# Modulation weights first in the load queue, own K behind own Q, squares added on VectorE, five key slots: one layer of a hybrid decoder on eight cores

## The chip, the cores and the metric

The kernel runs on the eight cores of one Trainium2 chip, one program on each. The metric is the device time in microseconds of the slowest core. Engines are named as the profile names them: PE is TensorE, DVE is VectorE, ACT is ScalarE, POOL is GpSimd, SP is the engine that issues most loads.

## The reference

The layer takes a prompt of 1024 tokens and, per core, one sample of 8 tokens with a paged past of 4096. Cut to what matters:

```
mod = silu(c) @ w_ada + b_ada ;  shift, scale, gate = split(mod, 3)
h = rms_norm(x, norm_w) * (1 + scale) + shift
proj = h @ w_in          # qa, fa, ia, ga, za (HGRN2 group), qb, kb, vb, zb (attention group)
A: gated linear recurrence (qa, fa, ia), sigmoid gate ga, per-head rms_norm, * silu(za)
B: q, k = rms_norm(qb), rms_norm(kb) in halves of 64;  v = vb
   differential attention over the prompt, and for the sample over the 4096 cached keys
   and values of its pages plus its own 8; relative bias; per-head rms_norm, * silu(zb)
x_new = x + gate * (concat(A, B) @ w_out)
outputs: x_new, k and v of the new tokens, the recurrent states
```

## The kernel before

Each core has one tile of 128 prompt tokens and one sample of 8 tokens as its own (`hO`, 136 columns per 128 channels, `OS`), and the other 896 prompt tokens (`PRE`) in two parts: `xA`, the first 512 (`XA`), and `xB`, the other 384. Channels lie on partitions, so a sum of squares over the 1024 channels (`KT_N` = 8 tiles) is a product with a matrix of ones, accumulated in PSUM over the eight tiles. Keys and values of the attention group are needed for all 1024 tokens, Q only for the own ones.

The front (lines 503 to 509, 537 to 549): SP issues `par`, `x_own`, the constants, four loads of `x_first` (512 KB each), `rel` and `buckets` for the bias table, and then the sixteen 512 KB loads of `w_ada` (`N_ADA`) through a ring of four buffers (`raw`, `RAW` = 4; a load waits until the one four before it was used). TensorE takes the loads at line 1290, four products each. Between them it sums the squares of the own tokens (1297, after load 1), those of xA (1302, two after each of loads 2 to 5, from a ring of three squares that ScalarE makes at 713), and builds the bias table (1309, after loads 6 to 10). Then the modulation is copied, turned (1314) and becomes `amp` and `shf` (966 to 973). `h_own` (745, 979, 982) applies them to the own rows, k tiles 0 to 3 on VectorE and 4 to 7 on ScalarE.

Everything behind that is a list of steps, `STEPS`, written out by hand in `schedule()`, which every engine walks in the same order, doing its own part of each step and waiting on semaphores. The backbone is `UNITS`: products of 1024 channels into one PSUM bank each, three banks in turn. An "own" unit has 8 products of plain fp32 weights from `raw` with `hO` (1359); "tok" and "pre" units need 24 products, since h and the weights are each split into a rounded part and a rest (`hT[..., 0/1]`, `Wh`, `Wl`; 1378 to 1380 and 1386 to 1388; weights split at 739 and 1012). The order is own Q (4 units), V for the tiles 0 to 3 of xA in two halves (8 units), own K (4), V for the other tiles, mixed with the first "pre" K units, then the rest. The steps named by `put(unit, ...)` come behind that unit on every engine.

For xA the split h is made by three steps per channel tile k: `h_val` (992, after a multiplication by `rsx` at 964), `h_hi` on ScalarE (752), `h_lo` (1004). For xB: squares on ScalarE (727, ring of three), eight sums on TensorE (1398) behind the first V units, then 998, 755 and 1007. `qk_sum` (1393), `qk_norm` (686, 687, 1032, for Q also 16 small copies at 1044) normalise own Q and own K.

The sample's cached keys come by 16 indirect loads on the POOL queue (594) into `KV`, three slots (`KVR`), which first hold three weight tiles (`direct`); key n waits for transpose n - 3 (the first three for the split of the weight in their slot). The POOL queue further holds the table stores (630 to 634, behind x_second), a memset behind `rsx_ok`, memsets behind all sixteen `h_lo` (643, 644), then the later keys, the 16 value loads (609) and the bias loads and masks. `turn_keys` (1083) transposes two keys on VectorE, `score` (1425) multiplies them with Q, `add_bias` (1070) adds the bias and takes the maximum; `score(c)` needs both transposes of its chunk, and from c = 2 the bias addition of c - 2. After nine chunks `s_max` (807) takes exponentials, `s_turn` (1435 to 1441) transposes them, `s_value` (1459) multiplies with the values.

## Time and profile before

| | |
|---|---|
| median of 3 runs | 452.72 us (448.98 to 466.29) |
| the profiled execution's own time | 449.93 us |
| its span, slowest core (core 0) | 448.1 us |
| spans of the eight cores | 435.8 to 448.1 us |
| PE busy | 385.7 us, 86% of the span |
| DVE, ACT, POOL busy | 158.4, 144.1, 54.6 us |
| HBM read, written | 63.36, 2.72 MB |

The profile is of one execution, on its slowest core. The span runs from the first to the last instruction. A busy engine is one with an instruction in flight; the granted clock of TensorE is given as a share of 2.4 GHz and has two levels, 1.00 and 0.50. A row of the timeline gives start, duration, engine, line, operation, output and input with shape, the count of instructions merged in it, and in brackets how long the engine was idle before it and what ended that.

### The profile page before, as it was taken

The numbers are of one execution on the slowest core, as the hardware profiler recorded it, in microseconds if no ns is written. First come the engines' busy times: TensorE is split into PE (matmuls) and PEld (weight loads), VectorE is DVE, ScalarE is ACT, GpSimd is POOL, SyncE is SP. The second block draws the span as 40 slices with busy tenths as digits, with TensorE's granted clock in tenths as the row PEclk, the third lists the DMA queues.
The fourth block names the chain that finished last, engine by engine and source line by source line (L and its number), as shares of the span: only waits on it lengthen the run. The fifth ranks groups of instructions, "written<-read, shape, count | busy, mean of one in ns | idle before, by whom it ended". The sixth has DMA issues, their size and how long they took to land.

```text
span 448.1 us, 7488 instructions; the slowest of 8 cores (435.8 to 448.1 us)
## 1 busy us (share of the span) xinstructions
PE 385.7 (86%) x3188; PEld 324.2 (72%) x3188; DVE 158.4 (35%) x376; ACT 144.1 (32%) x270; POOL 54.6 (12%) x67
## 2 busy tenths in 40 slices
PE   0089769997697789989789899999999899999996
PEld 0032139896586568778367679998889799899995
DVE  0101448538457221115434252004374446303014
ACT  3113136544012222123324433125565743311110
POOL 0000004212332307430023000000000000000000
PEclk9999969999799969999789899999999989999999
DMA  7975799553785727655204055762316000030163
GB/s 156 222 259 170 245 300 353 214 162 116 260 273 151 236 94 226 246 167 151 72 13 118 1 188 171 233 209 96 140 48 189 0 1 1 2 123 1 35 178 118
DMA packets 21609, 66.57 MB, mean 149 GB/s; under 512 B 4538, under 2 KB 5595, under 8 KB 21543
## 3 DMA queue, kind: packets, MB, share of 16 engines
q1 hardware_dynamic: 15112, 44.91, 32.3%
q0 software_dynamic: 5824, 21.04, 14.4%
q8 instruction: 25, 0.41, 0.4%
q10 hardware_dynamic: 640, 0.15, 0.3%
q14 instruction: 8, 0.07, 0.0%
HBM read 63.36 MB, written 2.72 MB: 147 GB/s over the span
## 4 chain that ended last, share of the span: by engine, by line
PE 53%; ACT 3%; DVE 3%; DMA 3%; issue 1%; another core or an unknown queue 1%; POOL 1%; DVEq 0%; ACTq 0%
PE proj L1386 7%; PE proj L1359 7%; PE proj L1387 6%; PE proj L1388 6%; PE proj L1378 4%; PE proj L1380 4%; PE proj L1379 4%; PE work L1502 2%; PE proj L1330 2%; PE work L1523 2%; DMA region<-cache_v,idx 2%; PE work L1600 1%; DMA raw<-w_out 1%; PE work L1459 1%
## 5 line engine op out<-in xcount | busy, mean ns | idle before, releaser
L1378 PE MATMUL proj<-Wh,hT 128*128 128x256 f32 (+1 forms) x288 | 85.8, 298 | 1.5 <-DVE region L1139 1.2
L1380 PE MATMUL proj<-Wh,hT 128*128 128x256 f32 (+1 forms) x288 | 81.1, 281 | 0.1
L1379 PE MATMUL proj<-Wl,hT 128*128 128x256 f32 (+1 forms) x288 | 81.2, 282 | 0.0
L1386 PE MATMUL proj<-hT,Wh 128*128 128x344 f32 (+2 forms) x160 | 58.8, 368 | 1.2 <-DVE Wl L1012 1.2
L1387 PE MATMUL proj<-hT,Wh 128*128 128x344 f32 (+2 forms) x160 | 56.4, 352 | 0.0
L1388 PE MATMUL proj<-hT,Wl 128*128 128x344 f32 (+2 forms) x160 | 56.0, 350 | 0.0
L1359 PE MATMUL proj<-hO,raw 128*128 128x136 f32 x384 | 52.6, 300 | 3.6 <-ACT hO L745 3.6
L1378 PEld LDWEIGHTS proj<-Wh,hT 128*128 128x128 f32 (+1 forms) x288 | 51.6, 179 | 5.4 <-issue 1.4
L1359 PEld LDWEIGHTS proj<-hO,raw 128*128 128x128 f32 x384 | 50.7, 208 | 6.0 <-issue 5.7
L1379 PEld LDWEIGHTS proj<-Wl,hT 128*128 128x128 f32 (+1 forms) x288 | 51.6, 179 | 2.1 <-issue 0.5
L1380 PEld LDWEIGHTS proj<-Wh,hT 128*128 128x128 f32 (+1 forms) x288 | 51.4, 178 | 1.3 <-issue 0.4
L1290 PE MATMUL work<-raw,small 128*32 128x512 f32 x64 | 18.1, 711 | 26.8 <-DMA raw<-w_ada 26.8
L1386 PEld LDWEIGHTS proj<-hT,Wh 128*128 128x128 f32 x160 | 31.8, 199 | 9.4 <-issue 6.4
L779 ACT ACTIVATE region<-proj 128x256 f32<-128x256 f32 x32 | 12.2, 382 | 69.6 <-PE proj L1380 66.0
L1388 PEld LDWEIGHTS proj<-hT,Wl 128*128 128x128 f32 x160 | 31.6, 198 | 1.8
L1387 PEld LDWEIGHTS proj<-hT,Wh 128*128 128x128 f32 x160 | 31.6, 198 | 1.8 <-issue 0.2
L1290 PEld LDWEIGHTS work<-raw,small 128*32 128x32 f32 x64 | 2.4, 116 | 37.6 <-issue 30.1
L666 POOL DMA_DIRECT2D sp<-region x1 | 0.6, 574 | 198.4 <-DVE region L1269 198.4
L1083 DVE STREAM_TRANSPOSE region<-region 128x1024 uint32<-128x1024 uint32 x16 | 19.3, 1231 | 12.7 <-PE work L1425 7.4
L594 POOL DMA_INDIRECT region<-cache_k,idx x16 | 15.9, 993 | 42.4 <-DVE region L1083 32.3
L1425 PE MATMUL work<-region 128*32 128x128 f32 (+1 forms) x288 | 11.3, 298 | 10.7 <-DVE small L1070 5.5
L769 ACT ACTIVATE region<-proj 128x136 f32<-128x136 f32 x24 | 6.6, 278 | 39.6 <-PE proj L1359 39.5
(232 smaller groups left out, 532.9 us busy)
## 6 DMA issues: line engine op xcount, KB each, us to landing
raw<-w_in SPq DMA_DIRECT2D x37, 512.0 KB, 5.1
raw<-w_ada SPq DMA_DIRECT2D x24, 512.0 KB, 4.6
raw<-w_out SPq DMA_DIRECT2D x8, 384.0 KB, 5.7
region<-x_first SPq DMA_DIRECT2D x4, 512.0 KB, 13.7
region<-up_scratch POOLq DMA_DIRECT2D x4, 448.0 KB, 5.3
region<-w_in SPq DMA_DIRECT2D x3, 512.0 KB, 10.3
region<-x_second SPq DMA_DIRECT2D x4, 384.0 KB, 10.5
raw<-w_out SPq DMA_DIRECT2D x2, 512.0 KB, 4.9
```

Source lines behind the costliest of these rows:

```text
L594: pool.indirect_dma_start(out=flat(KV[:, n % KVR]), out_offset=None, in_=cache_k, in_offset=bass.IndirectOffsetOnAxis(ap=idx_k[:, n:n + 1] ...
L779: act_fn(V[:, part, cols], bank[:, 0:256], ACT.Copy).then_inc(s["v_ok"], 1)
L1083: nc.vector.transpose(KTs[:, (n % 2) * 2 * SEC:(n % 2 + 1) * 2 * SEC].bitcast(U32), KV[:, n % KVR, :, :].rearrange("p i d -> p (i d)").bit ...
L1290: ins = mm(W[32 * c:32 * c + 32, 2, :], silu_c[:, k, :], raw[:, l % RAW, (c % 2) * SEC:(c % 2 + 1) * SEC], start=(k == 0), stop=(k == KT_N ...
L1359: ins = mm(bank[:, 0:OS], w[:, k * P:(k + 1) * P], hO[:, k, :], start=(k == 0), stop=(k == KT_N - 1))
L1378: mm(out, hT[:, k, 0, tok], wh, start=(k == 0), stop=False)
L1379: mm(out, hT[:, k, 0, tok], wl, start=False, stop=False)
L1380: ins = mm(out, hT[:, k, 1, tok], wh, start=False, stop=(k == KT_N - 1))
L1386: mm(bank[:, 0:c1 - c0], wh, hT[:, k, 0, c0:c1], start=(k == 0), stop=False)
L1387: mm(bank[:, 0:c1 - c0], wh, hT[:, k, 1, c0:c1], start=False, stop=False)
L1388: ins = mm(bank[:, 0:c1 - c0], wl, hT[:, k, 0, c0:c1], start=False, stop=(k == KT_N - 1))
L1425: ins = mm(W[32 * m:32 * m + 32, c % 2, gr * P:gr * P + w], Q[:, j, :], keys[:, :, :, j, :], start=(db == 0), stop=(db == 1))
```

## The change

Loads: only `par` is ahead of w_ada. The constants and x_own come behind its second load, `rel` and `buckets` behind the sixth; x_first comes behind the weight of own Q unit 0, the two `direct` weights behind that of unit 3, x_second and the third `direct` weight behind the last own K weight, mask and sample bias behind the weight of split 4.

Order: own K follows own Q at once, then the V units. The squares of xA are made in the steps behind the own Q units, added into the first buffer on VectorE, and summed over channels by one product with ones; the same for xB behind the first two V units. So TensorE has 2 such products in place of 16. The sum of the own squares comes after load 5, the table products after loads 8 to 12. The affine step of xA takes `rsx` along: `(x * amp) * rsx` at `h_val`, the shift added in `h_hi` (as the bias of the ScalarE instruction) and in `h_lo`. `h_own` gives six tiles to VectorE and two to ScalarE, and TensorE waits for the latter only at tile 6. Keys have five slots (`KEYS`), two of them in room that the squares had; the wait for all `h_lo` in the POOL queue stands behind key 3. Scores and bias additions move to other units, and the steps of the exponentials and values one unit back.

```diff
+OWN_D = 6
+SQA, SQB = 2, 3
...
-    units = own(QB)
+    units = own(QB) + own(KB)
     units += [("tok", VB, g, t) for g in range(2) for t in range(4)]
-    units += own(KB)
...
-    vr, k0, z0 = kb + 4, first_unit(KB, "pre"), first_unit(ZA, "own")
+    vr, k0, z0 = va + 8, first_unit(KB, "pre"), first_unit(ZA, "own")
     pre = [i for i, u in enumerate(UNITS) if u[0] == "pre"]
-    before = [("h_own", 0), *value(0), ("split", 0), *value(1), ("h_lo", 0)]
-    put(q0, *value(2), ("h_lo", 1), *value(3), ("h_lo", 2), ("split", 1))
-    put(q0 + 1, *value(4), ("h_lo", 3), *value(5), ("h_lo", 4))
-    put(q0 + 2, *value(6), ("h_lo", 5), *value(7), ("h_lo", 6))
-    put(q0 + 3, ("h_lo", 7), ("qk_sq", 0))
-    put(va, ("qk_sum", 0), ("xb_sq", 0), ("xb_sq", 1))
-    put(va + 1, ("qk_norm", 0), ("xb_sum", 0), ("xb_sum", 1), ("xb_sq", 2), ("xb_sq", 3), ("split", 2))
-    put(va + 2, ("xb_sum", 2), ("xb_sum", 3), ("xb_sq", 4), ("xb_sq", 5), ("split", 3))
-    put(va + 3, ("xb_sum", 4), ("xb_sum", 5), ("xb_sq", 6), ("xb_sq", 7))
-    put(va + 4, ("xb_sum", 6), ("xb_sum", 7), ("xb_rs", 0), *value(KT_N))
+    before = [("h_own", 0)]
+    for n in range(4):
+        put(q0 + n, *(("xa_sq", k) for k in (2 * n, 2 * n + 1)), *(("xa_sum", k) for k in (2 * n, 2 * n + 1)))
+    put(q0 + 3, ("xa_rs", 0))
+    put(kb, *value(0))
+    put(kb + 1, *value(1), ("h_lo", 0), *value(2), ("h_lo", 1), ("split", 0))
+    put(kb + 2, *value(3), ("h_lo", 2), *value(4), ("h_lo", 3), ("split", 1))
+    put(kb + 3, *value(5), ("h_lo", 4), *value(6), ("h_lo", 5), *value(7), ("h_lo", 6), ("h_lo", 7), ("qk_sq", 0))
+    for k in range(KT_N):
+        put(va + k // 4, ("xb_sq", k), ("xb_sum", k))
+    put(va + 1, ("xb_rs", 0), ("qk_sum", 0), ("split", 2), *value(KT_N))
     for k in range(KT_N, 2 * KT_N):
-        u = va + 5 + (k - KT_N) // 2
+        u = va + 2 + (k - KT_N) // 2
         if k + 1 < 2 * KT_N:
             put(u, *value(k + 1))
         put(u, ("h_lo", k))
-    put(va + 6, ("h_split", 0))
-    put(kb + 3, ("qk_sq", 1))
-    put(vr, ("qk_sum", 1))
-    put(vr + 1, ("qk_norm", 1))
-
-    score_at = [kb + c for c in range(NCH + 1)]
-    put(va + 6, ("turn_keys", 0))
+        if k == KT_N + 1:
+            put(u, ("split", 3))
+    put(va + 3, ("qk_norm", 0), ("qk_sq", 1))
+    put(va + 4, ("qk_sum", 1), ("turn_keys", 0))
+    put(va + 5, ("h_split", 0))
+    put(va + 6, ("qk_norm", 1))
+
+    score_at = [va + 4, va + 5, va + 7, vr, vr + 1, vr + 2, vr + 3, vr + 4, vr + 5]
     for c in range(NCH + 1):
         u = score_at[c]
         put(u, ("score", c))
         put(u, ("turn_keys", c + 1))
         if c:
-            put(u, ("add_bias", c - 1))
+            put(max(u, va + 7), ("add_bias", c - 1))
     put(score_at[NCH], ("add_bias", NCH), ("s_max", 0))
-    for u, (turned, at) in enumerate(((vr + 5, k0), (k0 + 1, k0 + 2), (k0 + 3, k0 + 4), (k0 + 5, k0 + 6))):
+    for u, (turned, at) in enumerate(((k0, k0 + 1), (k0 + 2, k0 + 3), (k0 + 4, k0 + 5), (k0 + 5, k0 + 6))):
         put(turned, ("s_turn", 2 * u), ("s_turn", 2 * u + 1))
...
+    def sq_at(k, n):
+
+        return 0 if k == 0 else 1 + (k - 1) % (n - 1)
+
+    def key_slot(n):
+
+        if n % KEYS < KVR:
+            return flat(KV[:, n % KEYS])
+        at = (KEYS - 1 - n % KEYS) * DM
+        return region[:, at:at + DM]
...
-        sp.dma_start(hO[:, :, :], a["x_own"]).then_inc(xo_in, 16)
-        sp.dma_start(cst[:, :], a["constants"]).then_inc(cst_in, 16)
-        for k in range(0, KT_N, 2):
-            sp.dma_start(xA[:, k:k + 2, :], a["x_first"][:, k:k + 2, :]).then_inc(xa_in[k // 2], 16)
-        sp.dma_start(rel[0:33, :], a["rel"]).then_inc(hot_in, 16)
-        sp.dma_start(hot[0:33, :], a["buckets"]).then_inc(hot_in, 16)
...
+            if l == 1:
+                sp.dma_start(cst[:, :], a["constants"]).then_inc(cst_in, 16)
+                sp.dma_start(hO[:, :, :], a["x_own"]).then_inc(xo_in, 16)
+            if l == 5:
+                sp.dma_start(rel[0:33, :], a["rel"]).then_inc(hot_in, 16)
+                sp.dma_start(hot[0:33, :], a["buckets"]).then_inc(hot_in, 16)
         for l in range(N_ADA, N_LOADS):
             load(l)
-            if l == load_of("unit", 1):
+            if l == load_of("unit", 0):
+                for k in range(0, KT_N, 2):
+                    sp.dma_start(xA[:, k:k + 2, :], a["x_first"][:, k:k + 2, :]).then_inc(xa_in[k // 2], 16)
+            if l == load_of("unit", 3):
                 weights(direct[0], *HEAVY[0], direct_in[0])
                 weights(direct[1], *HEAVY[1], direct_in[1])
-            if l == load_of("unit", 3):
+            if l == load_of("unit", KB0 + 3):
 
                 sp.wait_ge(s["tab_t"], TCH)
                 for k in range(0, KT_N, 2):
                     sp.dma_start(xB[:, k:k + 2, :], a["x_second"][:, k:k + 2, :]).then_inc(xb_in[k // 2], 16)
                 weights(direct[2], *HEAVY[2], direct_in[2])
-            if l == load_of("unit", KB0 + 3):
+            if l == load_of("split", 4):
 
                 sp.dma_start(negm[:, :], a["masked"].partition_broadcast(P)).then_inc(negm_in, 16)
                 sp.wait_ge(tab_out, 16 * 9)
...
-            if n >= KVR:
-                pool.wait_ge(s["transposed"], n - KVR + 1)
-            else:
+            if n >= KEYS:
+                pool.wait_ge(s["transposed"], n - KEYS + 1)
+            elif n < KVR:
                 pool.wait_ge(s["split_ok"], n + 1)
-            pool.indirect_dma_start(out=flat(KV[:, n % KVR]), out_offset=None, in_=cache_k,
-                                    in_offset=bass.IndirectOffsetOnAxis(ap=idx_k[:, n:n + 1], axis=0)).then_inc(k_in[n % KVR], 16)
+            elif n == KVR:
+
+                pool.wait_ge(s["sq_used"], 2)
+            pool.indirect_dma_start(out=key_slot(n), out_offset=None, in_=cache_k,
+                                    in_offset=bass.IndirectOffsetOnAxis(ap=idx_k[:, n:n + 1], axis=0)).then_inc(k_in[n % KEYS], 16)
...
-        for n in range(KVR, KVR + 2):
-            keys(n)
+        keys(KVR)
 
         pool.wait_ge(s["h_lo"], 2 * KT_N)
         nc.gpsimd.memset(vx, 0.0)
         nc.gpsimd.memset(S[:, :, SUSE:SROW], 0.0).then_inc(s["szero"], 1)
-        for n in range(KVR + 2, 2 * NCH):
+        for n in range(KVR + 1, 2 * NCH):
...
+        def xa_sq(k):
+            act.wait_ge(xa_in[k // 2], 16)
+            if k >= SQA:
+                act.wait_ge(s["sq_added"], k - 1)
+            act_fn(sqa[sq_at(k, SQA)], xA[:, k, :], ACT.Square).then_inc(s["sq_ok"], 1)
+
+        def xa_rs(_):
+            act.wait_ge(s["sq_used"], 1)
+            rsqrt(rsx[:, 0:XA], W[:, 1, :], DM, s["rsx_ok"])
+
         def xb_sq(k):
             act.wait_ge(xb_in[k // 2], 16)
+            if k == 0:
+                act.wait_ge(s["sq_used"], 1)
             if k >= SQB:
-                act.wait_ge(s["sqb_used"], k - SQB + 1)
-            act_fn(sqb[k % SQB], xB[:, k, :], ACT.Square).then_inc(s["sqb_ok"], 1)
+                act.wait_ge(s["sq_added"], KT_N - 1 + k - 2)
+            act_fn(sqb[sq_at(k, SQB)], xB[:, k, :], ACT.Square).then_inc(s["sq_ok"], 1)
 
         def xb_rs(_):
-            act.wait_ge(s["sqb_used"], KT_N)
+            act.wait_ge(s["sq_used"], 2)
...
-                act_fn(hT[:, k, 0, 0:XA], xA[:, k, :], ACT.Copy).then_inc(s["h_hi"], 1)
+                act_fn(hT[:, k, 0, 0:XA], xA[:, k, :], ACT.Identity, bias=shf[:, k, 0:1]).then_inc(s["h_hi"], 1)
...
-            for k in range(4, KT_N):
+            for k in range(OWN_D, KT_N):
...
-        dve.wait_ge(s["rsx_ok"], 1)
-        for k in range(KT_N):
-            tt(xA[:, k, :], xA[:, k, :], rsx[:, 0:XA], ALU.mult)
...
-                ts(xA[:, k, :], xA[:, k, :], amp[:, k, 0:1], shf[:, k, 0:1], ALU.mult, ALU.add).then_inc(s["h_val"], 1)
+                if k == 0:
+                    dve.wait_ge(s["rsx_ok"], 1)
+                stt(xA[:, k, :], xA[:, k, :], amp[:, k, 0:1], rsx[:, 0:XA], ALU.mult, ALU.mult).then_inc(s["h_val"], 1)
...
-                tt(hT[:, k, 1, 0:XA], xA[:, k, :], hT[:, k, 0, 0:XA].bitcast(F32), ALU.subtract).then_inc(s["h_lo"], 1)
+                stt(hT[:, k, 1, 0:XA], xA[:, k, :], shf[:, k, 0:1], hT[:, k, 0, 0:XA].bitcast(F32),
+                    ALU.add, ALU.subtract).then_inc(s["h_lo"], 1)
...
+        def added(squares, k, part_):
+            if k:
+                dve.wait_ge(s["sq_ok"], KT_N * part_ + k + 1)
+                if k > 1:
+                    dve.wait_ge(s["sq_added"], (KT_N - 1) * part_ + k - 1)
+                tt(squares[0], squares[0], squares[sq_at(k, len(squares))], ALU.add).then_inc(s["sq_added"], 1)
...
-            if 2 <= l < 2 + KT_N // 2:
-                for k in (2 * (l - 2), 2 * (l - 2) + 1):
-                    pe.wait_ge(s["sqa_ok"], k + 1)
-                    mm(W[:, 1, :], ones, sqa[k % SQA], start=(k == 0), stop=(k == KT_N - 1)).then_inc(s["sqa_used"], 1)
-            c = l - 2 - KT_N // 2
...
-                if i == 0:
-                    pe.wait_ge(s["ho_act"], 1)
-                    pe.wait_ge(s["ho_dve"], 1)
                 for k in range(KT_N):
+                    if i == 0 and k == 0:
+                        pe.wait_ge(s["ho_dve"], 1)
+                    if i == 0 and k == OWN_D:
+                        pe.wait_ge(s["ho_act"], 1)
...
+        def xa_sum(k):
+            if k == KT_N - 1:
+                pe.wait_ge(s["sq_added"], KT_N - 1)
+                mm(W[:, 1, :], ones, sqa[0], start=True, stop=True).then_inc(s["sq_used"], 1)
+
         def xb_sum(k):
-            pe.wait_ge(s["sqb_ok"], k + 1)
-            mm(W[:, 0, 0:XB], ones, sqb[k % SQB], start=(k == 0), stop=(k == KT_N - 1)).then_inc(s["sqb_used"], 1)
+            if k == KT_N - 1:
+                pe.wait_ge(s["sq_added"], 2 * (KT_N - 1))
+                mm(W[:, 0, 0:XB], ones, sqb[0], start=True, stop=True).then_inc(s["sq_used"], 1)
```

## Rows read from the trace of the kernel before

**Rows 1.** The page, its first line, core 0.

```profile
span 448.1 us, 7488 instructions; the slowest of 8 cores (435.8 to 448.1 us)
```

**Rows 2.** Windows: stretch, length, PE, PEld, DVE, ACT, POOL busy, clock, DMA share, GB/s.

```profile
0.00:10.00 10.00, 0.00 (x0) 0.00 (x0) 0.72 (x7) 3.77 (x4) 0.98 (x6) 1.00 0.73 146
10.00:20.00 10.00, 0.00 (x0) 0.00 (x0) 1.14 (x10) 2.00 (x5) 0.00 (x0) 1.00 0.96 220
20.00:30.00 10.00, 6.20 (x26) 3.20 (x28) 0.00 (x0) 0.00 (x0) 0.00 (x0) 1.00 0.85 289
...
50.00:60.00 10.00, 6.47 (x24) 0.97 (x22) 0.43 (x2) 0.42 (x2) 0.00 (x0) 0.83 0.82 254
60.00:70.00 10.00, 6.08 (x31) 5.87 (x32) 6.95 (x16) 6.02 (x14) 0.00 (x0) 0.66 1.00 313
70.00:80.00 10.00, 9.71 (x77) 9.15 (x76) 6.38 (x11) 6.15 (x13) 5.92 (x10) 1.00 1.01 363
```

**Rows 3.** Timeline of PE, 0 to 75 us.

```profile
23.80 3.11 PE L1290 MATMUL work<-raw,small 128*32 128x512 f32 x8 [23.80 <-DMA raw<-w_ada]
...
29.62 1.05 PE L1290 MATMUL work<-raw,small 128*32 128x512 f32 x4
30.60 1.98 PE L1302 MATMUL work<-region,cst 128*128 128x512 f32 x4
...
56.03 3.44 PE L1290 MATMUL work<-raw,small 128*32 128x512 f32 x8 [1.97 <-DMA raw<-w_ada]
...
64.58 9.97 PE L1359 MATMUL proj<-hO,raw 128*128 128x136 f32 x64 [3.56 <-ACT hO L745]
```

**Rows 4.** Timeline of DVE, 0 to 110 us.

```profile
61.54 0.79 DVE L979 TENSOR_TENSOR hO<-hO,small 128x512 f32<-128x512 f32 x2
...
67.42 0.69 DVE L1004 TENSOR_TENSOR hT<-region,hT 128x512 fp32r<-128x512 f32 x1
...
83.70 0.78 DVE L1032 SCALAR_TENSOR_TENSOR region<-region,par_sb 128x544 f32<-128x544 f32 x1 [6.18 <-ACT region L687]
84.52 3.23 DVE L1044 COPY region<-region 32x32 f32<-32x32 f32 x16
...
98.67 0.61 DVE L998 SCALAR_TENSOR_TENSOR region<-region,small 128x384 f32<-128x384 f32 x1
```

**Rows 5.** Timeline of ACT, one square of xA.

```profile
14.65 0.63 ACT L713 ACTIVATE region<-region 128x512 f32<-128x512 f32 x1 [0.20 <-DMA region<-x_first]
```

**Rows 6.** Timeline of PE, 90 to 160 us.

```profile
90.04 1.45 PE L1398 MATMUL work<-region,cst 128*128 128x384 f32 x4
...
104.00 2.02 PE L1359 MATMUL proj<-hO,raw 128*128 128x136 f32 x16
107.41 1.08 PE L1425 MATMUL work<-region 128*32 128x128 f32 x32 [1.39 <-DVE region L1083]
...
113.61 1.90 PE L1425 MATMUL work<-region 128*32 128x128 f32 x32 [3.07 <-DVE region L1083]
...
156.72 0.61 PE L1435 MATMUL work<-small,cst 128*128 128x1 f32 x4 [1.93 <-ACT region L807]
...
159.02 0.77 PE L1386 MATMUL proj<-hT,Wh 128*128 128x512 f32 x1 [1.20 <-DVE Wl L1012]
```

**Rows 7.** Timeline of POOL, then of DVE: two key loads, a transpose.

```profile
112.70 0.94 POOL L594 DMA_INDIRECT region<-cache_k,idx  x1 [0.65 <-DVE region L1083]
...
119.11 1.25 DVE L1083 STREAM_TRANSPOSE region<-region 128x1024 uint32<-128x1024 uint32 x1 [2.24 <-DMA region<-cache_k,idx]
```

**Rows 8.** Windows of V units 5 to 7 and of the first pre unit.

```profile
95.20:103.90 8.70, 8.70 (x74) 8.57 (x73) 5.24 (x10) 5.56 (x10) 0.00 (x0) 1.00 0.28 69
159.00:163.00 4.00, 3.98 (x10) 3.13 (x10) 1.68 (x3) 0.00 (x0) 0.00 (x0) 0.50 0.76 235
```

**Rows 9.** Timeline of POOL (a value load), then of PE (its use).

```profile
184.55 0.94 POOL L609 DMA_INDIRECT region<-cache_v,idx  x1 [0.31 <-issue]
...
190.80 1.40 PE L1459 MATMUL work<-region 128*16 128x128 f32 x44
```

44 lines of the change are left out of this document (20 added, 24 removed).

## The prediction

> **What bounds the kernel now.** I read the page first. The span is 448.1 us [rows 1] and the profiled execution took 449.93 us, so 1.83 us lie around the span; the median of the three runs shown is 452.72 us, 0.6% above it. I predict from the profiled execution. TensorE is busy 86% of the span, and from the first own Q unit on it is the engine everything else feeds, so what the change can win is TensorE's idle time and TensorE's own removed work, and only where the change reaches: up to the first "pre" K unit.
>
> Next I read the windows of the first 80 us [rows 2] and TensorE's timeline there [rows 3]. TensorE does nothing until 23.80 us: the 4.1 MB of x_own, constants, x_first, table inputs and the first modulation weight come through one queue in that order, at 146 and 220 GB/s in the first two stretches. Then it is the pace setter: between two w_ada loads (four products, 1.05 us) it runs two sums of squares, 1.98 us, so it takes a 512 KB load every 3.0 us. Its last modulation product ends at 59.5 us, and 5.1 us later, after the modulation chain, own Q starts at 64.58.
>
> Third, TensorE's timeline between 74 and 170 us. V units cost 2.9 us each (three in 8.7 us, [rows 8]), each of the four with two x_second sums costs 1.2 to 1.3 us more [rows 6]. In the score stage it waits for transposed keys and for the bias addition: 1.4 and 3.1 us and more, some 10 us in all, and behind such waits the granted clock is at its lower level, so that a score takes 1.90 instead of 1.08 us. At 156.72 it waits 1.93 us for the exponentials, at 159.02 another 1.20 us for the weights' low part, and from 159 to 163 us the granted clock is 0.50 [rows 6, 8]. That unit ends at 167.4, my milestone: after it the two kernels have the same TensorE work but for the places of the value products.
>
> **Modulation ahead of x.** The bytes that must land for the last w_ada are now 16 x 0.524 = 8.4 MB, x_own 0.56, constants 0.44, tables 0.32, small ones 0.2: 9.9 MB instead of 12. Core 0 moves 1.5 + 2.2 = 3.7 MB by 20 us [rows 2]. The other 6.2 MB go at about 310 GB/s, which is the 313 of the saturated stretch 60 to 70 and the 254 at a share of 0.82 before it: 20 us, so the last load lands at 40 and its products end at 41. TensorE doesn't pace this: 16 x 1.05 = 17 us, with own squares and table products under 26, after a first landing near 6. Ends: at 363 GB/s (stretch 70 to 80) 38.5 us; at the 220 of 10 to 20 us, 49.5 us. I take 41, a gain of 18.5 us at this point. The Trainium skill's "HBM Reference" (Specifications) puts a core's effective share at about 358 GB/s; the stretch at 363 agrees with it, the stretches at 220 to 313 lie below. By that page the estimate for this point would be about 38.5 us.
>
> **Own rows split 6:2 over VectorE and ScalarE.** The pair of VectorE instructions (0.79 us, [rows 4]) grows by 4 x 64 columns, 0.27 us, so 2.1 us for both pairs against 1.6; ScalarE, which ended last (3.6 us wait ahead of own Q, [rows 3]), has half its work and is needed only at k = 6. Modulation chain 4.4 instead of 5.1 us: own Q starts at 45.4. Were VectorE late instead it would be back at 5.1.
>
> **Own Q, x_first behind it, own K.** Behind the first QB weight the queue holds x_first, 2.1 MB: at 313 GB/s QB1 lands 9 us after 41, at 50; QB2 and QB3 at 51.8 and 53.5. The first own unit runs at the low clock, 3.9 us (four took 9.7 us in rows 3, where the stretch's mean clock is 0.66 [rows 2]), the later ones 2.0 [rows 6]. So Q1 starts at 50.2 and Q3 ends at 55.6: 0.9 + 1.5 us idle. The squares: ScalarE 0.63 us [rows 5], VectorE's addition 0.69 [rows 4], and since only one buffer turns over they alternate, 1.4 us a pair. ScalarE's first two squares come before Q1's copy, the other six after it (52.5): 52.5 + 6 x 1.4 = 60.9. TensorE sits in front of the one remaining sum from 55.6 to 60.9, 5.3 us, where today eight sums (8 x 0.99) lie in the modulation stretch. The sum takes 1 us, 2 at the low clock; rsx is there at 63.8. Own K runs from 62.4 to 70.5.
>
> The affine step is 16 VectorE instructions of 512 columns. Their price: between the 0.61 of 384 columns and the 0.79 of 544 [rows 4], spaced 0.66; plus two weight splits of 1.2 (1024 columns, twice an addition's 512) and some 3 us in which VectorE waits for ScalarE's rounded part, which stands behind the own K copies in ScalarE's queue. 63.8 + 10.6 + 2.4 + 3 = 80. The first V unit needs h_lo up to k = 7, so it ends at 80.5, 7 us of idle time in it. Ends: 76 without ScalarE's waits, 84 if each pair waits. The eight multiplications by rsx (4.9 us) that vanish lay in time in which VectorE idles; worth nothing.
>
> **x_second.** Its squares run in ScalarE behind V0's and V1's copies, added on VectorE: V1 ends at 83.4, the last addition at 86.3, so 2.9 us of waiting, 0.7 for the one sum and 0.8 for qk_sum: 87.9. Before, four units paid 1.3 each: nearly the same. V2 to V4 and qk_sum 1 end at 97.3. VectorE from rsx (88.2) to the first two transposes: 13 instructions x 0.57, two splits 2.35, the Q norm with its 16 copies 0.79 + 3.23 [rows 4], transposes 2.4, 16.1 us, hence 104.3: TensorE waits 7 us for score 0. In the kernel before, own K units filled this kind of wait.
>
> **Key slots.** Four loads go out before the POOL queue reaches its wait for all 16 h_lo; the fifth and all later stand behind it and the memsets. Score 0 ends 105.4, V5 (low clock) 109.8, h_lo 15 at 111, two memsets and the step to the next issue 1.4 us (estimate): key 4 issued at 112.5, key 5 1.25 later, landing 6.4 us after issue (112.70 to 119.1 in rows 7): 120.1. Then transpose 1.25, qk_norm of K 1.5, bias 0.5: score 2 at 123.4 instead of 117, 6.4 us of idle time. Behind it five slots hold: a key is asked for five transposes ahead, about 10 us, against 6.4 to land, so the rest runs at TensorE's pace: six V units, five scores of 1.05, a low-clock stretch of 1.5: 124.5 + 18 + 5.7 + 1.5 = 149.7.
>
> **Queues moved past.** x_second stands behind KB3's load and lands by about 69; POOL's nine table stores then take until 76. SP waits for them with the mask and 16 bias loads, now behind the load of split 4, until about 88; split 5's weight is behind them and is used near 149, the bias first at 122. Keys 2 and 3 wait for split 2 and for the last sum, both done by 90, and are first transposed at 105. All of that is hidden by 14 us or more; in the starved case below it comes out.
>
> **The handover to pre K.** Splits 4 and 5 now stand ahead of s_max in both queues, and the first s_turn behind the first pre unit. So the waits of 1.93 and 1.20 us go, and the low clock of [rows 8] with them (a pre unit of 5.6 instead of 8.5 us). 149.7 + 5.6 + 1.1 (s_turn) = 156.4 against 167.5: 11.1 us earlier. Cover: if TensorE arrived with the splits late, 3 us come back.
>
> **Value products.** s_value 2 now follows s_value 1 after two V units, some 9.5 us, not 13. Before, the last of its four loads was issued 6.25 us before its use [rows 9], and takes as long to land. So up to 1.8 us new wait, 1.0 us of old ones gone: 0.8. From there on nothing differs. Span 448.1 - 11.1 + 0.8 = 437.8; with 1.8 around it 439.6 us.
>
> **Rivals.**
> A, the queue is starved, and the result slower. If all eight cores streaming at once get 200 GB/s through the whole front (the first 4.1 MB took until 23.8 us here, [rows 3]), modulation ends at 53, own Q's weights wait for x_first, KB3 lands at 88, and K, the affine step and x_second follow the queue: my own-stage sum grows by 6 on top of the 12: 439.6 + 18 = 457.5. It decides from about 230 GB/s down. For it: 220 in the second stretch. Against: 289 to 363 in all later ones, when the same eight cores stream.
> B, the waits of my chain overlap better: ScalarE's rounded parts come on time (-4) and h_lo 15 is done earlier, so that keys 4 and 5 come under V6 and V7 (-4): 431.5. For it: VectorE is busy only 5.2 of 8.7 us in the stretch of V5 to V7 [rows 8]. Against: a transpose that needs a key behind the memsets did wait for it, at 119.11 [rows 7].
> C, the clock. I charged the low clock to four places; there are seven idle stretches of 2 to 7 us. If every one is followed by a stretch at 1.2 GHz, as after 113.61, each costs 1.7 us more, and the modulation products too run at half rate (2.1 us per load, above the 1.7 of the queue): +5 + 2, so 446.5. The Trainium skill's "TensorE: Matmul & The Clock Gate" (Part 1) says the default state is throttled and activity releases it; the score at 113.61, 1.90 us behind 3.07 us of waiting, agrees [rows 6].
> D, the queue stays at 225 GB/s through the modulation alone and recovers behind it: its end at 47.5, the time 446. Rows 2 have such a rate only where x_first and the tables were in the queue, or where TensorE paced it.
>
> **Numbers.** Forecast 0.45, A 0.08, B 0.20, C 0.17, D 0.10. The forecast alone spans 435 to 444; with B, and C and D, 430 to 449. The runs can tell about 2%, 9 us, from no change: below 443.7 is faster. All of B, most of the forecast and a little of C and D lie there: 0.62; same 0.31; slower needs A at its worst: 0.07.
>
> **What would show it.** The last L1290 product (w_ada) at 38 to 44 us; own Q near 45; one sum of squares on TensorE with 3 to 5 us idle ahead; a first V unit spread over 5 us or more waiting for h_lo; a wait of 4 us or more ahead of score 0 and another ahead of score 2, with a key load issued right after POOL's memsets; no wait for the exponentials; the first pre unit under 6.5 us. I am wrong if modulation ends after 47, if scores run without waits, or if value products wait over 4 us.

## The result and the profile after

The changed kernel takes 454.85 us (median of 26 runs), the kernel before 451.06 us (26 runs on the same chips). The ratio is 1.0078, with a 95% interval of 1.0045 to 1.011: slower by three quarters of a per cent. That lies inside the 2% that I had counted as no change, but the interval leaves out 1. I forecast 439.6 us, faster.

In some executions of every kernel here the cores of a die run at a lower clock for long, as cores 6 and 7 do in the profiled execution of the changed kernel (0.87 against 0.92 to 0.96), so ratios and averages over cores leave such executions out, and of this one I read core 0, which is also the core shown of before.

Span and mean granted clock by core, changed kernel:

```profile
core 0: 446.7 us, clock 0.931
...
core 3: 454.0 us, clock 0.921
...
core 6: 463.2 us, clock 0.870
```

TensorE's timeline on core 0 of the changed kernel, from the last w_ada product to the handover:

```profile
39.46 0.60 PE L1325 MATMUL work<-raw,small 128*32 128x512 f32 x2
...
44.89 3.61 PE L1391 MATMUL proj<-hO,raw 128*128 128x136 f32 x16 [2.87 <-DVE hO L1001]
50.35 7.57 PE L1391 MATMUL proj<-hO,raw 128*128 128x136 f32 x48 [1.85 <-DMA raw<-w_in]
62.21 2.08 PE L1431 MATMUL work<-region,cst 128*128 128x512 f32 x2 [4.29 <-DVE region L1037]
...
77.22 0.55 PE L1410 MATMUL proj<-Wh,hT 128*128 128x256 f32 x1 [5.08 <-issue]
...
88.99 1.65 PE L1436 MATMUL work<-region,cst 128*128 128x384 f32 x2 [3.46 <-DVE region L1037]
...
111.40 1.94 PE L1463 MATMUL work<-region 128*32 128x128 f32 x32 [6.85 <-DVE region L1118]
...
131.85 1.94 PE L1463 MATMUL work<-region 128*32 128x128 f32 x32 [7.26 <-DVE small L1105]
...
160.66 0.50 PE L1418 MATMUL proj<-hT,Wh 128*128 128x512 f32 x1
...
166.33 0.50 PE L1473 MATMUL work<-small,cst 128*128 128x1 f32 x4
```

The modulation ends at 40.1 us, not 59.5, and own Q starts at 44.89, not 64.58 [rows 3]. Then come five waits in a row of 1.9, 4.3, 5.1, 3.5 and 6.9 us and, ahead of score 2, one of 7.3. L1463 (score 0) starts at 111.40 against 107.41 [rows 6]: after an own stage that began 19.7 us earlier, TensorE is 4 us late. At the end the handover is as clean as hoped: pre K (L1418, the first pre unit) follows the last score at once and there is no wait for the exponentials or for the weights' low part, where before there were 1.93 and 1.20 us [rows 6].

The medians over the eight cores of the two profiled executions say the same, in us:

| | modulation ends | own Q | score 0 | score 2 | scores end | pre K starts | first pre unit ends |
|---|---|---|---|---|---|---|---|
| before | 57.0 | 62.4 | 105.2 | 118.2 | 150.1 | 157.9 | 165.8 |
| after | 39.1 | 43.8 | 111.5 | 131.5 | 159.8 | 159.8 | 165.8 |

The key loads and their first transposes. POOL, then VectorE, core 0 of the changed kernel:

```profile
119.33 0.53 POOL L661 MEMSET region<- 128x512 f32 x1 [22.13 <-DVE hT L1029]
...
120.21 1.56 POOL L613 DMA_INDIRECT region<-cache_k,idx  x1 [0.16 <-issue]
```

```profile
125.17 1.25 DVE L1118 STREAM_TRANSPOSE region<-region 128x1024 uint32<-128x1024 uint32 x1 [4.22 <-DMA region<-cache_k,idx]
```

POOL stood 22.13 us in front of the wait for the last `h_lo`; key 4 is issued at 120.21, behind the memsets, and VectorE waits 4.22 us for its landing. That is the wait I forecast, 7.7 us later than I forecast it.

Windows of core 0 of the changed kernel (columns as in rows 2):

```profile
40.00:50.00 10.00, 4.68 (x22) 4.04 (x20) 3.38 (x9) 2.77 (x7) 0.00 (x0) 0.66 0.99 303
50.00:60.00 10.00, 7.57 (x48) 7.27 (x48) 3.35 (x5) 3.77 (x8) 0.00 (x0) 0.83 0.97 331
60.00:70.00 10.00, 7.79 (x49) 6.76 (x50) 4.81 (x7) 4.37 (x9) 0.38 (x1) 0.83 0.93 299
70.00:80.00 10.00, 4.92 (x32) 4.74 (x31) 8.12 (x12) 5.09 (x8) 6.76 (x11) 0.77 0.99 286
80.00:90.00 10.00, 6.54 (x39) 5.82 (x39) 5.75 (x10) 5.67 (x12) 0.00 (x0) 0.84 0.43 87
90.00:100.00 10.00, 8.78 (x58) 7.84 (x58) 5.94 (x9) 5.71 (x10) 2.75 (x3) 0.88 0.55 177
100.00:110.00 10.00, 3.65 (x25) 2.93 (x24) 8.28 (x25) 4.34 (x8) 0.00 (x0) 0.80 0.25 80
110.00:120.00 10.00, 8.60 (x99) 7.79 (x100) 5.71 (x8) 1.89 (x3) 0.67 (x2) 0.69 0.00 0
120.00:130.00 10.00, 4.59 (x39) 4.39 (x37) 3.94 (x4) 2.03 (x4) 6.52 (x8) 0.83 0.65 186
130.00:140.00 10.00, 8.15 (x96) 7.27 (x97) 5.07 (x16) 0.38 (x1) 2.85 (x3) 0.66 0.82 254
```

No stretch of ten microseconds between 40 and 140 us has the full clock. A mean clock of c in a window of 10 us is 20 x (1 - c) us at the lower level. Summed over the windows from 20 to 200 us, core 0 of the changed kernel is 44 us at the lower level, core 0 of before 24.

Why is it a little slower, when the median core reaches the end of the first pre unit at the same time? Core 0 flatters the change: in the profiled execution of before it is the slowest core, with 448.1 us, and in that of the changed kernel an ordinary one, with 446.7. Over all executions the mean span of the eight cores is 446.4 us for the changed kernel (16 executions) and 442.4 for the kernel before (58, beside the runs below). So the ordinary core loses 4 us. It is not that the cores differ more: the slowest lies 4.5 us above the median core, before 5.8. The mean granted clock over the cores of these executions is 0.935 against 0.962, which is 24 us more at the lower level in a span of 446, much as on core 0. Run 3 below tests that.

Within one execution the clock falls on some cores and not on others. On core 3 it fell in the middle of the modulation, and its last w_ada product ended at 45.4 us. TensorE, core 3 of the changed kernel:

```profile
33.05 1.05 PE L1325 MATMUL work<-raw,small 128*32 128x512 f32 x4 [1.11 <-DMA raw<-w_ada]
34.03 1.57 PE L1340 MATMUL proj<-region 33*128 33x512 f32 x2
35.54 1.92 PE L1325 MATMUL work<-raw,small 128*32 128x512 f32 x4
```

Four w_ada products still take 1.05 us behind a wait of 1.11 us; the next four, from 35.54 on, take 1.92. Of cores 0 to 5 this one is the slowest. The ends of the modulation lie between 36.8 and 45.4 us over the cores; before they lay between 55.8 and 59.5.

### The profile page after: what moved, and what is told of

Same layout as the page of the kernel before. It is cut to its first block, busy times and chain, and to the rows that moved or that the text cites. A ratio compares the mean times of both kernels' runs of the same rounds, so it can differ in the third digit from the quotient of the medians.

```text
span 463.9 us, 7447 instructions; the slowest of 8 cores (440.7 to 463.9 us)
## 1 busy us (share of the span) xinstructions
PE 400.1 (86%) x3160; PEld 342.7 (74%) x3160; DVE 167.7 (36%) x382; ACT 143.6 (31%) x266; POOL 55.5 (12%) x67
## 4 chain that ended last, share of the span: by engine, by line
PE 73%; DMA 9%; DVE 7%; ACT 5%; issue 3%; POOL 1%; SPq 0%; DVEq 0%; ACTq 0%
PE proj L1391 10%; PE proj L1418 7%; PE proj L1410 7%; PE proj L1419 7%; PE proj L1420 7%; PE proj L1411 6%; PE proj L1412 6%; DMA raw<-w_ada 4%; DMA raw<-w_in 3%; PE proj L1361 2%; PE work L1463 2%; PE work L1540 2%; PE work L1325 2%; DVE region L1037 2%; PE work L1561 2%
## 5 line engine op out<-in xcount | busy, mean ns | idle before, releaser
L1410 PE MATMUL proj<-Wh,hT 128*128 128x256 f32 (+1 forms) x288 | 90.4, 314 | 6.0 <-issue 5.1
L1411 PE MATMUL proj<-Wl,hT 128*128 128x256 f32 (+1 forms) x288 | 86.3, 300 | 0.0
L1412 PE MATMUL proj<-Wh,hT 128*128 128x256 f32 (+1 forms) x288 | 86.2, 299 | 0.0
L1410 PEld LDWEIGHTS proj<-Wh,hT 128*128 128x128 f32 (+1 forms) x288 | 57.6, 200 | 10.4 <-issue 7.5
L1391 PE MATMUL proj<-hO,raw 128*128 128x136 f32 x384 | 56.3, 315 | 6.7 <-DMA raw<-w_in 3.9
L1391 PEld LDWEIGHTS proj<-hO,raw 128*128 128x128 f32 x384 | 54.9, 223 | 9.7 <-issue 5.1
L1418 PE MATMUL proj<-hT,Wh 128*128 128x344 f32 (+2 forms) x160 | 60.1, 376 | 0.0
L1411 PEld LDWEIGHTS proj<-Wl,hT 128*128 128x128 f32 (+1 forms) x288 | 57.5, 200 | 1.5 <-issue 0.2
L1412 PEld LDWEIGHTS proj<-Wh,hT 128*128 128x128 f32 (+1 forms) x288 | 57.5, 200 | 1.0
L1419 PE MATMUL proj<-hT,Wh 128*128 128x344 f32 (+2 forms) x160 | 57.5, 360 | 0.0
L1420 PE MATMUL proj<-hT,Wl 128*128 128x344 f32 (+2 forms) x160 | 57.4, 358 | 0.0
L1418 PEld LDWEIGHTS proj<-hT,Wh 128*128 128x128 f32 x160 | 33.8, 211 | 8.2 <-issue 6.9
L1419 PEld LDWEIGHTS proj<-hT,Wh 128*128 128x128 f32 x160 | 33.8, 211 | 1.5 <-issue 0.2
L1420 PEld LDWEIGHTS proj<-hT,Wl 128*128 128x128 f32 x160 | 33.7, 210 | 1.4
L1463 PE MATMUL work<-region 128*32 128x128 f32 (+1 forms) x288 | 10.8, 298 | 13.1 <-DVE region L1118 6.8
```

The lines of the kernel that those rows point to most:

```text
L1391: ins = mm(bank[:, 0:OS], w[:, k * P:(k + 1) * P], hO[:, k, :], start=(k == 0), stop=(k == KT_N - 1))
L1410: mm(out, hT[:, k, 0, tok], wh, start=(k == 0), stop=False)
L1411: mm(out, hT[:, k, 0, tok], wl, start=False, stop=False)
L1412: ins = mm(out, hT[:, k, 1, tok], wh, start=False, stop=(k == KT_N - 1))
L1418: mm(bank[:, 0:c1 - c0], wh, hT[:, k, 0, c0:c1], start=(k == 0), stop=False)
L1419: mm(bank[:, 0:c1 - c0], wh, hT[:, k, 1, c0:c1], start=False, stop=False)
```

## The experiments

My theory 1, once the trace was read, was that the front's gain and the handover's are real, and that both are given back by VectorE's chain and the keys ahead of scores 0 and 2. The rivals were the clock, and the place of own K. The runs come on several chips, so each is compared through its own runs of the kernel before. Between two kernels I take the difference of their ratios; that is a comparison over two intervals, and I use it only where these don't meet or the milestones agree.

**1. Key loads taken out from behind the memsets (from the changed kernel).**

```diff
         keys(KVR)
+        keys(KEYS)
+        pool.wait_ge(s["h_val"], 2 * KT_N)
+        keys(KVR + 1)
 
         pool.wait_ge(s["h_lo"], 2 * KT_N)
...
-        for n in range(KVR + 1, 2 * NCH):
+        for n in range(KEYS + 1, 2 * NCH):
```

> The changed kernel, but on the POOL queue the sixth key goes out behind the fourth, and the fifth waits for the affine step (h_val) only, ahead of the memsets. Theory 1 (up to score 2 the stretch is paced by VectorE's chain and by the key loads that stand behind the last h_lo): score 2 starts at 126 to 128 instead of 131.9 us on core 0, the milestone (end of the first pre unit) and the time fall by 3 to 5 us against the changed kernel. Theory 2 (what costs is the low clock behind the waits, or a bound further on): the wait ahead of score 2 shrinks but the time falls by under 2 us.

Measured: 450.29 us, ratio 0.9924 (0.9875 to 0.9973), 1.5% or some 7 us below the changed kernel. That is more than was expected, though the two intervals of half a per cent reach down to it. Score 2 comes at 127.1 instead of 131.5 (median of the cores). TensorE on core 0 of this run, at score 2, where it waits 7.26 us in the changed kernel:

```profile
127.32 1.08 PE L1466 MATMUL work<-region 128*32 128x128 f32 x32 [1.13 <-DVE small L1108]
```

So the wait for keys 4 and 5 was on the path, at 4.4 us of it, and the score behind the shorter wait runs at the full clock (1.08 us, not 1.94).

**2. The Q norm ahead of the second half of x (from the changed kernel).**

```diff
+    put(va, ("qk_sum", 0))
     for k in range(KT_N):
         put(va + k // 4, ("xb_sq", k), ("xb_sum", k))
-    put(va + 1, ("xb_rs", 0), ("qk_sum", 0), ("split", 2), *value(KT_N))
+    put(va + 1, ("qk_norm", 0), ("xb_rs", 0), ("split", 2), *value(KT_N))
...
-    put(va + 3, ("qk_norm", 0), ("qk_sq", 1))
+    put(va + 3, ("qk_sq", 1))
```

> The changed kernel, but own Q's norm (4.0 us of VectorE) is made while TensorE sums the squares of x_second, ahead of the affine step of x_second, and not between it and the first transposes. Theory 1: score 0 starts 3 to 4 us earlier (107 to 108 instead of 111.4), the last h_lo and key 4 with it, time 3 to 4 us less. Theory 2, or a bound in the key transfers: score 0 earlier, milestone unchanged within 1 us.

Measured: 450.88 us, 0.9972 (0.9926 to 1.0018), 1% below the changed kernel. On core 0 the wait ahead of score 0 falls from 6.85 to 2.99 us, and the one ahead of score 2 stays (7.42). In the median score 0 is only 1.6 us earlier, 109.9, not the expected 3 to 4, and score 2 is 2 us earlier, 129.5: part of what one wait loses goes to another. On core 0 the wait for the weights' low part (made by VectorE behind the norm) grows from 1.22 to 3.06 us.

**3. Throwaway products in the waits (from the changed kernel).** The run adds 22 products of ones with the constants, 512 columns each, in front of six waits; nothing reads what they write.

```diff
+        def fill(n):
+            for _ in range(n):
+                mm(W[:, 2, :], ones, cst[:, 0:512], start=True, stop=True)
...
+    put(q0, ("fill", 1))
+    put(q0 + 3, ("fill", 3))
```

> The changed kernel plus 22 throwaway products (128x512, 1 us each at the high clock) into an unused PSUM bank, put into the six waits of TensorE: ahead of Q1 (1), the xA sum (3), V0 (4), the xB sum (3), score 0 (5), score 2 (6). They fit into waits of 1.9, 4.3, 5.1, 3.5, 6.9 and 7.3 us. Theory 1: TensorE does 20 us more and the time is unchanged within 2 us, or it falls by what the low clock costs there, 2 to 4 us. Theory 2 (the low clock is most of what was given back): the time falls by 6 us or more. If TensorE's own work were the bound, it would rise by some 20 us.

Measured: 452.6 us, 0.9976 (0.9926 to 1.0026). With some 20 us of work added for TensorE the kernel is 1% faster than the changed kernel. TensorE's waits on core 0 of this run between 40 and 135 us (total, count, longest) show where the added work went; in the changed kernel the same places had 4.3, 6.8 and 5.1 us:

```profile
PE work L1439 <- DVE region L1041: 2.6, 1, 2.6
PE work L1471 <- DVE region L1122: 2.6, 1, 2.6
...
PE proj L1414 <- issue: 1.7, 1, 1.7
```

So TensorE's own work costs nothing there, which means VectorE, ScalarE and the loads set the pace of this stretch, and the low clock behind the waits costs about 1% of the time, 4 us. The mean clock is back at 0.960, and so is the mean span of the eight cores: 442.7 us, as before on that chip, against 446.4 in the changed kernel. That is about the expected size (2 to 4 us), and rival C had the mechanism.

**4. The handover alone (from the kernel before).** Only the places of the last score, of the exponentials' turns and of the values are the changed kernel's.

```diff
-    score_at = [kb + c for c in range(NCH + 1)]
+    score_at = [kb + c for c in range(NCH)] + [vr + 5]
...
-    for u, (turned, at) in enumerate(((vr + 5, k0), (k0 + 1, k0 + 2), (k0 + 3, k0 + 4), (k0 + 5, k0 + 6))):
+    for u, (turned, at) in enumerate(((k0, k0 + 1), (k0 + 2, k0 + 3), (k0 + 4, k0 + 5), (k0 + 5, k0 + 6))):
```

> The kernel before, with one part of the change alone: score 8 and the exponentials one unit later, so that splits 4 and 5 stand ahead of them, and the first turn of the exponentials behind the first pre unit. Prediction's price for this part: the waits of 1.93 and 1.20 us and the low clock in the first pre unit go, 4 to 6 us. Rival: the value products, asked for later in shorter spacing, take it back by waiting for their loads: under 1.5 us gained.

Measured: 444.1 us (443.3 to 444.28), ratio 0.9835 (0.9781 to 0.9889): 7.4 us faster than before, and the best of all kernels here. TensorE on core 0 of this run, the last score and the first and last product of the first pre unit:

```profile
150.42 0.46 PE L1425 MATMUL work<-region 128*32 128x32 f32 x32
150.81 0.50 PE L1386 MATMUL proj<-hT,Wh 128*128 128x512 f32 x1
...
156.22 0.39 PE L1388 MATMUL proj<-hT,Wl 128*128 128x512 f32 x1
```

The unit takes 5.8 us here. Before, it ended 8.4 us behind the start of its first product at 159.02, with the clock at 0.50 for four of them [rows 6, 8]. This part of the change does what the prediction says of it. These are only four executions, and in them the cores lay close together (the slowest 2.9 us above the median core, 6.6 before on that chip). The mean span of the eight cores fell by 3.8 us, to 438.9; the rest of the 7.4 us is the smaller spread, which the edit doesn't explain.

**5. Own K ahead of the V units (from run 4).** SP's list of loads is written as before, and x_second is issued at the same time (56.2 us on core 0, 56.5 in run 4). The scores begin at V unit 6, the affine steps of x_second and own K's norm stand earlier among the V units.

```diff
-    units = own(QB)
+    units = own(QB) + own(KB)
...
-    units += own(KB)
-    score_at = [kb + c for c in range(NCH)] + [vr + 5]
+    score_at = [va + 6, va + 7] + [vr + c for c in range(6)] + [vr + 5]
```

> The kernel before with the handover of b1 and own K moved ahead of the V units, its scores two to four units earlier and the affine steps of x_second one unit earlier; loads, sums of squares on TensorE and three key slots stay as before. Theory 3 (moving own K takes the filler out of the score stage, and that is where the front's gain goes): the waits ahead of scores grow by 4 us or more and the time is 3 to 6 us above b1_handover (about 447 to 450 against 444.1). Theory 1 (what is lost comes from squares and affine step standing behind the late x_first): own K does no harm where h is ready, time within 2 us of b1_handover.

Measured: 454.41 us, 1.0106 (1.0036 to 1.0176). Against run 4 that is 2.7% or some 12 us more, with the same front, and not the expected 3 to 6; the first pre unit ends 9 us later in the median of the cores. VectorE on core 0 of this run, as its work for the first half of x ends:

```profile
72.34 1.47 DVE L1003 TENSOR_TENSOR hT<-region,hT 128x512 fp32r<-128x512 f32 x2
88.55 0.78 DVE L1031 SCALAR_TENSOR_TENSOR region<-region,par_sb 128x544 f32<-128x544 f32 x1 [14.74 <-ACT region L686]
```

VectorE, on whose chain the scores depend, has nothing to do for 14.74 us while TensorE works off own K. Everything hung on the V units (the second half of x, the norms, the key turns) starts four units later, and the own K units are no longer there to fill the waits ahead of the scores: score 0 waits 7.52 us and comes at 119.0 in the median, 13.6 later than in run 4. One side effect has a part in it. The mask and bias loads stand behind own K's last weight in SP's queue, and that weight now comes ahead of the weight of split 3. ScalarE and TensorE wait for that one, core 0:

```profile
96.26 1.06 ACT L738 ACTIVATE Wh<-raw 128x1024 fp32r<-128x1024 f32 x1 [4.07 <-DMA raw<-w_in]
98.72 0.36 PE L1377 MATMUL proj<-Wh,hT 128*128 128x256 f32 x1 [1.46 <-DVE Wl L1011]
```

So some 1.5 of the 12 us may be this queue's, and the run prices the move of own K together with the places of the steps that hang on it, not own K alone.

**6. The own rows' tile of V earlier, so that V fills in ahead of the scores (from the changed kernel).**

```diff
-    units += [("tok", VB, g, t) for g in range(2) for t in range(4)]
+    units += [("tok", VB, 0, t) for t in (0, NT, 1, 2, 3)] + [("tok", VB, 1, t) for t in range(4)]
```

> The changed kernel, but the own rows are split into their two parts behind the first own Q unit, where VectorE is idle, and the V unit of the own tile (first half) runs behind V0, in TensorE's waits, and no longer behind score 2; scores 7 and 8 both follow the last V unit ahead of pre K. Theory 1: the waits up to score 2 swallow the unit, VectorE has 1.3 us less to do there, the milestone and the time fall by 2.5 to 4 us. If TensorE were the bound in that stretch: unchanged.

Measured: 451.73 us, 1.0046 (1.0 to 1.0091). This can't be told from the changed kernel, where 2.5 to 4 us less were expected. The run also makes the own rows' part of that tile's input earlier and puts the last two scores into one unit. Score 2 comes at 132.1 (131.5 in the changed kernel), and on core 0 TensorE still waits 6.48 us ahead of score 0 and 7.22 ahead of score 2: the unit filled the wait ahead of the sum of xB (0.63 us, 3.46 in the changed kernel), which didn't hold up the scores.

**7. Runs 1, 2 and 6 together.**

> e1_keys, e2_qnorm and e4_own together. Theory 1: the three gains are along one chain and add, less what overlaps: 9 to 13 us below the changed kernel, about 438 to 442 in the fast runs. Theory 2: not below 446.

Measured: 448.44 us, 0.9943 (0.9899 to 0.9988), 6 us below the changed kernel where 9 to 13 were expected, and no better than run 1 alone. The gains don't add. On core 0 the wait ahead of score 0 is 2.99 us, but the one for the weights' low part is now 5.19 (1.22 in the changed kernel): what is taken from one wait shows up in another.

**8. x_first back ahead of part of the modulation weights (from the changed kernel).** x_first is issued behind w_ada load 9 instead of behind own Q's first weight.

> The changed kernel with x_first issued behind the tenth of the sixteen w_ada loads and not behind own Q's first weight. Modulation and the start of own Q come 6 to 7 us later. Theory 1: what follows is a chain of squares behind own Q's copies, so of those 7 us some come back (no wait for own Q's weights, 1.9 us): time 3 to 6 us above the changed kernel. Theory 4 (x_first lands too late, and the squares wait for it): the time falls or stays.

Measured: 460.48 us, 1.0274 (1.0197 to 1.035), 8.8 us above the changed kernel where 3 to 6 were expected. Own Q starts at 55.5 instead of 43.8 and the first pre unit ends at 174.3 instead of 165.8. So within the changed kernel 11.7 us at the front are worth 8.6 behind it: the front's gain is not hidden. It is spent by what follows.

The 11.7 us are more than x_first's bytes (6 to 7 us expected). TensorE waits for a w_ada load behind x_first and then runs at its lower clock. Core 0 of this run:

```profile
35.62 1.92 PE L1325 MATMUL work<-raw,small 128*32 128x512 f32 x4 [5.93 <-DMA raw<-w_ada]
...
54.01 10.23 PE L1391 MATMUL proj<-hO,raw 128*128 128x136 f32 x64 [2.87 <-DVE hO L1001]
69.39 1.97 PE L1431 MATMUL work<-region,cst 128*128 128x512 f32 x2 [5.14 <-DVE region L1037]
...
84.69 0.55 PE L1410 MATMUL proj<-Wh,hT 128*128 128x256 f32 x1 [5.09 <-issue]
```

This run also separates two things. On core 0 x_first is issued from 22.3 us on and has landed by 35, long before own Q, and still TensorE waits 5.14 us ahead of the sum and 5.09 ahead of V: from the start of own Q to V unit 0 it takes 30.8 us in the median, against 33.6 in the changed kernel and 9.7 in the kernel before. So it is the place of the squares, the sum and the affine step behind the own Q units that opens the chain, and the late landing of x_first has 3 us of it at most. In the changed kernel x_first has landed by 49 us on core 0, and no square there waits for it either.

**9. Sums of the first half added on VectorE (from run 4).** One product with ones stands behind w_ada load 3 instead of eight behind loads 2 to 5.

```diff
-            if 2 <= l < 2 + KT_N // 2:
-                for k in (2 * (l - 2), 2 * (l - 2) + 1):
-                    pe.wait_ge(s["sqa_ok"], k + 1)
-                    mm(W[:, 1, :], ones, sqa[k % SQA], start=(k == 0), stop=(k == KT_N - 1)).then_inc(s["sqa_used"], 1)
+            if l == 3:
+                pe.wait_ge(s["sqa_added"], KT_N - 1)
+                mm(W[:, 1, :], ones, sqa[0], start=True, stop=True).then_inc(s["sqa_used"], 1)
```

> b1_handover plus one more part of the change, in the order of loads that the kernel before has: the squares of xA are added on VectorE while w_ada streams, with one product with ones in place of eight. TensorE no longer takes 3.0 us for each of four w_ada loads, so the queue sets the pace: modulation ends at 48 to 50 instead of 57 us, everything behind it moves with it. Theory 3 (the step list behind the front is what makes a front gain count): the whole gain arrives, 6 to 9 us below b1_handover, 435 to 438 us. Theory 1 in its strict form (the stretch behind is paced by VectorE and the key loads, whatever comes before): under 3 us.

Measured: 447.88 us, 0.9936 (0.9898 to 0.9974). Seven products of a microsecond less, and the kernel is 1% slower than run 4; the modulation ends at 59.4, not earlier than run 4's 57.2. The 1% lies in the slowest core, 7.7 us above the median core here and 2.9 in run 4; the mean span, 437.9 us, is as far below the one of before on its chip (4.6) as run 4's (3.8). The expectation missed. Windows of core 1 from 30 to 50 us, run 4 first, then this run:

```profile
30.00:40.00 10.00, 10.00 (x29) 2.77 (x28) 0.00 (x0) 4.12 (x8) 0.00 (x0) 1.00 0.62 194
40.00:50.00 10.00, 9.79 (x34) 2.04 (x32) 6.99 (x14) 2.86 (x7) 0.00 (x0) 1.00 0.75 209
```

```profile
30.00:40.00 10.00, 7.16 (x20) 1.48 (x20) 7.00 (x14) 2.01 (x4) 0.00 (x0) 0.72 0.85 258
40.00:50.00 10.00, 10.00 (x16) 1.56 (x16) 0.00 (x0) 1.79 (x3) 0.00 (x0) 0.50 0.55 154
```

With less to do TensorE waited for loads and its clock fell to 0.50. At that level it needed the whole 10 us for 16 products, and loads came at 154 GB/s; my reading, which run 12 tests, is that it freed their buffers late. Cores 2 and 6, whose clock stayed at 1.00 or fell only to 0.83 in these windows, ended the modulation at 52.1 and 49.5.

**10. Both halves added on VectorE (from run 9).**

> b3_sums with the squares of xB added on VectorE too and one sum in place of eight. TensorE saves 4 x 1.3 us behind the first V units and pays 0.7. In the order of before the last addition is long done when TensorE comes to the sum behind the fifth V unit. If TensorE is the bound there: 3 to 4 us less than b3_sums. If the score stage waits for VectorE and the keys anyway: the same within 1.5 us, the waits ahead of scores longer by what was saved.

Measured: 452.16 us, 1.0038 (0.9986 to 1.009), another 1% more than run 9, where 3 to 4 us less, or no change, were expected. On core 0 TensorE now waits 7.6 us for the weights' low part, which VectorE makes behind additions that themselves wait for squares: taking seven products of 0.7 us from TensorE put their replacement into the queue on which V depends.

**11. Own K back behind the first V units (from the changed kernel).** The front, the sums, the slots and the handover stay; the Q norm stands as in run 2.

```diff
-    units = own(QB) + own(KB)
+    units = own(QB)
     units += [("tok", VB, g, t) for g in range(2) for t in range(4)]
+    units += own(KB)
```

> The changed kernel with own K back between the first eight V units and the rest, scores and bias additions as in the kernel before, own Q's norm as in e2_qnorm; w_ada first, x_first behind own Q's first weight, VectorE's additions, five key slots and the handover stay. Theory 3 (own K ahead of V is what gives the front back): TensorE waits some 20 us for h ahead of V0, which own K filled, but the waits ahead of scores 0 and 2 fall under 5 us together; 4 to 8 us below the changed kernel. Rival (x_first behind w_ada is what gives it back): V0 can't start before 78 either way, against 74 before; the time is within 2 us of the changed kernel, and waits only change place.

Measured: 446.6 us, 0.9931 (0.9894 to 0.9968), 1.5% below the changed kernel, as expected, and still 1% above run 4 (in the mean span of the cores, against before on its chip, 2.9 us below it where run 4 is 3.8). TensorE on core 0 of this run:

```profile
78.45 0.55 PE L1409 MATMUL proj<-Wh,hT 128*128 128x256 f32 x1 [11.50 <-DVE Wl L1046]
92.42 0.91 PE L1435 MATMUL work<-region,cst 128*128 128x384 f32 x2 [3.46 <-DVE region L1036]
```

Own K no longer covers the chain squares, sum, root, affine step, and TensorE waits 11.50 us ahead of V (some 20 were expected). The waits ahead of scores 0 and 2 are 0.39 and 2.22 us in turn. With own Q 17 us earlier than in run 4, V unit 0 starts no earlier: 78.45 us, where before the own Q units, 9.7 us from 64.58 on, end at 74.3 [rows 3].

**12. Run 9 with throwaway products in the modulation.** One of 256 columns stands behind each of w_ada loads 2 to 15 (nothing reads it).

```diff
+            if l >= 2:
+                mm(W[:, 0, 0:256], ones, cst[:, 0:256], start=True, stop=True)
```

> b3_sums with one throwaway product of 256 columns (ones times constants, 0.5 us at the full clock, its result read by nothing) behind each of the last 14 w_ada loads. Theory 1 (b3 missed because TensorE, with only 1.05 us of work per load, sits at its lower clock and then takes 2.1 us or more per load): the added 7 us of TensorE work make the modulation end EARLIER than the 59.4 us (median of the cores) of b3_sums, 50 to 55 us, the granted clock between 30 and 50 us is above 0.85 on most cores, and the run is 439 to 444 us, at or below b1_handover's 444. Rival (the queue delivers the loads late whatever TensorE does, or another wait sets the pace): the modulation ends at 59 to 60 us as in b3_sums, and the run stays within 0.5% of b3_sums, 446 to 450 us. If added products only cost their own time the end moves to 63 or later and the run to 451 or above.

Measured: the modulation ends at 55.1 us (median of the cores; the runs are on different chips) against 59.4 in run 9, and the granted clock is 1.00 on all eight cores from 30 to 50 us. Core 1 of this run:

```profile
30.00:40.00 10.00, 10.00 (x35) 2.65 (x33) 7.00 (x14) 2.43 (x5) 0.00 (x0) 1.00 0.80 256
40.00:50.00 10.00, 10.00 (x36) 2.94 (x32) 0.00 (x0) 1.73 (x4) 0.00 (x0) 1.00 0.69 207
```

More work gives an earlier end, so the clock was the cause in run 9: in the second window 207 GB/s come in where 154 did, and TensorE issues 36 instructions, the throwaway ones among them, where it issued 16. The time, 451.98 us beside 457.76 of before on that chip (4 and 7 executions), settles nothing: four of the eight cores of the profiled execution have a mean clock of 0.91, the others 0.97, and the executions of before beside it look the same. At the first pre unit the gain has gone again, 160.1 against 159.9 us. So the expected 439 to 444 us are not shown, and what takes the gain away I did not test.

## Why the prediction was wrong

The measured milestone (the end of the first pre unit and its s_turn) on core 0 is 166.69 + 0.63 = 167.3 us. I had 156.4 and before has 167.4. In order of the prediction's parts:

| step | predicted | core 0 after |
|---|---|---|
| modulation ends; own Q starts | 41; 45.4 | 40.1; 44.9 |
| Q1 starts; own Q ends | 50.2; 55.6 | 50.4; 57.9 |
| last xA addition; VectorE has rsx | 60.9; 63.8 | 62.2; 65.7 |
| affine step done | 80 | 82.0 |
| V1 ends; last xB addition | 83.4; 86.3 | 85.5; 88.9 |
| VectorE begins behind rsx 2 | 88.2 | 92.8 |
| first two transposes done | 104.3 | 111.4 |
| key 4 issued | 112.5 | 120.2 |
| score 2 | 123.4 | 131.9 |
| pre K starts | 149.7 | 160.7 |
| end of first pre unit and s_turn | 156.4 | 167.3 |

Of the 10.9 us at the milestone 2.1 are there when V1 ends, 5.0 come between there and score 0, 1.4 between scores 0 and 2, and 2.5 from there to pre K. The forecast of 439.6 us, a time of the slowest core, is missed by 15.3: the slowest core lies 4.5 us above the median one on average, and core 0 of this profile is an ordinary core.

**Modulation ahead of x, own rows 6:2.** Both held within a microsecond on core 0: own Q's start was right to 0.5 us. I missed that cores differ: on core 3 the clock fell in the modulation, which rival C named.

**Own Q and the affine step.** Each wait was there at about its size: 1.85 for QB1 (0.9 predicted), 4.29 ahead of the sum (5.3), 5.08 in front of V0. The stage came out 2 us longer: Q1 to Q3 took 7.57 us for 48 products, 0.158 each, against 0.126 at 2.0 us a unit, so they ran partly at the lower clock, and the squares that stand behind Q1's copy started 1.1 us late. The sum itself took 2.08 us, as I had allowed for.

**x_second: the step that failed.** I put VectorE's chain from rsx to the transposes at 16.1 us from 88.2, made of busy times alone. It began at 92.8, took 18.6 us and ended 7.1 us late. The parts: rsx itself came 3.6 us late (V1 ended 2.1 later, and the sum took 1.65 us at the lower clock, not 0.7); then VectorE sat 3.86 us behind its last addition, of which the last microsecond is ScalarE's half of the split, which stands ahead of VectorE's half; another 1.11 us ahead of the second split; and 1.45 us for the Q norm. VectorE, core 0 of the changed kernel:

```profile
92.79 1.23 DVE L1047 TENSOR_TENSOR Wl<-region,Wh 128x1024 fp32r<-128x1024 f32 x1 [3.86 <-ACT Wh L761]
...
98.02 1.22 DVE L1047 TENSOR_TENSOR Wl<-raw,Wh 128x1024 fp32r<-128x1024 f32 x1 [1.11 <-ACT Wh L761]
...
102.81 0.78 DVE L1067 SCALAR_TENSOR_TENSOR region<-region,par_sb 128x544 f32<-128x544 f32 x1 [1.45 <-ACT region L705]
103.62 3.21 DVE L1079 COPY region<-region 32x32 f32<-32x32 f32 x16
```

The sum was 3.6 + 1.0 + 1.1 + 1.4 = 7.1. I had added VectorE's instructions as if nothing made them wait, where each crosses to ScalarE and back.

**Key slots.** The mechanism is right, and run 1 shows that it is on the path. The issue came 0.9 us behind h_lo 15 (1.4 predicted), only all of it 7.7 us later. From the issue to the first transpose it took 5.0 us (120.21 to 125.17), not 6.4.

**Scores.** From score 2 to pre K I had 26.3 us, measured 28.8: the window from 130 to 140 us has a clock of 0.66, 6.8 us at the lower level, which cost up to 3.4 us where I charged 1.5 for the stretch. This is rival C again. I priced it at 5 + 2 us for the whole kernel; run 3 gave back some 4. The Trainium skill's "TensorE: Matmul & The Clock Gate" (Part 1) says that the default state is throttled and activity releases it; the trace agrees behind the waits of 6.85 and 7.26 us, where a score takes 1.94 us and not 1.08.

**Own K moved.** In my text it was a unit like others, priced at 8.1 us wherever it stands. I wrote that own K units had filled this kind of wait before, and charged the wait ahead of score 0, but not that VectorE's work on x_second, hung on the V units, starts four units later. Run 5 prices that move together with the steps hung on it: 9 us at the first pre unit, of which some 1.5 may be the late weight. Within the changed kernel it is smaller, because own K there covers part of the chain behind x_first: run 11 gets back 6 to 7 us, 4 to 5 of which run 2 had for the Q norm alone, so the rest is 2 us or so and inside the intervals.

**The handover, the value products.** Both as predicted: the waits are gone and the unit takes 5.8 us (5.6). The value products wait 2.0 us for their loads and 1.0 before, so 1.0 us is new, where I had 0.8. TensorE on core 0 of the changed kernel behind 168 us (total, count, longest):

```profile
PE work L1497 <- DMA region<-cache_v,idx: 2.0, 3, 1.2
```

From the milestone on core 0 needs 446.7 - 167.3 = 279.4 us against 448.1 - 167.4 = 280.7 before; where the other 2.3 us went I did not look into.

**The balance.** Run 4 puts the handover at -7.4 us. With the changed kernel at +3.5 us, all the rest of the change together costs 11 us, if the two may be subtracted; in the mean span of the cores it is 4.0 + 3.8, 8 us. And that though its front starts own Q 18.6 us earlier. From the start of own Q to V unit 0 it takes 9.7 us before and 33.6 in the changed kernel (medians of the cores), 8 of them own K. The work that lay under the modulation before (eight squares and their sum) and the affine step, most of which lay under own Q, now come behind own Q and are open but for what own K covers. With own K taken out of that place it is still 31.9 us (run 11), and with x_first loaded ahead 30.8 (run 8): the order of the steps makes it, not the landing of x_first. What is ahead is own Q alone, 9.7 us of work, and V unit 0 starts 5.0 us later than before. From there to the end of the first pre unit the changed kernel needs 87.9 us against 93.6, although own K (8 us) and the handover's waits are gone from this part; the waits ahead of scores 0 and 2 (6.85 and 7.26 us on core 0, 1.39 and 2.55 before) take what is missing. Of the rivals none was right alone: A's queue didn't starve (286 to 331 GB/s from 40 to 80 us), B's overlap didn't happen, D's modulation end (47.5) was seen on no core of this execution. C had the mechanism of part of the miss, though not the size of the whole.

I said I would be wrong if modulation ended after 47, scores ran without waits or value products waited over 4 us. None of these happened, and the forecast was wrong all the same. The signs I named were of places. The miss was in sums between them.

## What to carry to other kernels

When a load is moved ahead, ask what work lay under the old order, and where in the steps of each engine that work stands now: here the load that was moved back cost 3 us at most, and the steps moved behind other units with it opened some 16 us of waits and slow stretches ahead of V, own K taken off. A chain that crosses between two engines costs the waits at each crossing, which busy times of one engine don't show; and a step hung on a unit moves with the unit, so moving four units of "filler" can move an engine's whole queue. Test parts alone before taking them together: here the smallest edit was worth 1.7%, and everything around it took that and more. And compare more than one core over more than one execution: core 0 of one profile each showed the changed kernel 1.4 us ahead, the mean of the cores over all of them 4 us behind.

## What the runs showed of the hardware

Taking work from TensorE can make it slower. In run 9 it had 7 us less to do in the modulation, its granted clock fell to 0.50 on six of eight cores where it waited for loads, and the modulation ended 2.2 us later than in run 4 (medians); 14 products of 0.7 us added in run 12 held the clock at 1.00 and brought the end 4.3 us forward. Each core falls or doesn't on its own: within one execution of run 9 the ends of the modulation lie between 49.5 and 63.0 us. Putting work into waits can cost nothing and give time back: 20 us of throwaway products in run 3 brought the mean clock from 0.935 to 0.960 and the time down by 1%.
